# Output projection in blocks of 512 columns, with the mixers' steps in another order

### Which function is being tuned?

```python
h = layer_norm(x, ln_in_g, ln_in_b)                       # 256 tokens, D = 2048, f32
z = einsum("btd,dc->btc", h, w_in)                        # 2048 -> 4096
lru_x, lru_g, conf_v, conf_g = four quarters of z         # 1024 channels each
a_in  = causal_conv(lru_x, 4 taps)
r     = sigmoid(a_in @ w_a + b_a); i = sigmoid(a_in @ w_x + b_x)   # 16 heads of 64
log_a = -8 * r * softplus(-lambda)
a_out = gelu(lru_g) * scan(a = exp(log_a), u = sqrt(-expm1(2 * log_a)) * i * a_in)
b_c   = causal_conv(conf_v * sigmoid(conf_g), 31 taps)
b_out = silu(layer_norm(b_c, conf_ln_g, conf_ln_b))
mix   = einsum("btc,cd->btd", concat(a_out, b_out), w_out)         # 2048 -> 2048
h     = layer_norm(ALPHA * h + mix, ln1_g, ln1_b)
# top-1 of 4 groups, then top-2 of its 8 experts of 2048 -> 512 -> 2048, for each token
ffn   = sum over the 32 experts of weight * w_down(silu(h @ w_gate) * (h @ w_up))
out   = layer_norm(ALPHA * h + ffn, ln2_g, ln2_b)
```

### Which lines change?

The output projection works in four blocks of 512 columns; all four blocks take the conformer half first and then the recurrence half, each half of a block in two units of four channel tiles. The order of the chunks of the input projection changes, and the steps of the recurrence stand inside the 31-tap convolution of the third and fourth pair; gates, drive and gelu stay in PSUM. The split conformer output gets tiles of its own, and the part that multiplies the gelu comes after all four scans. After the second norm, TensorE turns the scaled activations back and ScalarE copies them out as the tokens, where GpSimd had multiplied by the gain and VectorE had added the shift. The upper part of the first weight unit is made ahead of the activations', the small gate weights are loaded after the first weight chunk, and two gathers in place of one stand ahead of the first expert piece.

```diff
-IN_ORDER = [("value", 0), ("gate", 0), ("value", 1), ("gate", 1), ("x", 0), ("g", 0), ("value", 2), ("gate", 2),
-            ("value", 3), ("gate", 3), ("x", 1), ("g", 1), ("x", 2), ("x", 3), ("g", 2), ("g", 3)]
-OUT_ORDER = [(0, 1), (1, 1), (0, 0), (1, 0)] + [(n, half) for n in range(2, OUT_CHUNKS) for half in (1, 0)]
-OUT_LAST = [2 * len(IN_ORDER) + OUT_ORDER.index((n, 0)) + 1 for n in range(OUT_CHUNKS)]
-OUT_BANK = (0, 6, 4, 2)
-LRU_BANK = (6, 6, 7, 6)
+IN_ORDER = [("value", 0), ("gate", 0), ("value", 1), ("gate", 1), ("x", 0), ("gate", 2), ("value", 2), ("gate", 3),
+            ("x", 1), ("value", 3), ("x", 2), ("x", 3), ("g", 0), ("g", 1), ("g", 2), ("g", 3)]
+OUT_ORDER = [(n, half) for half in (1, 0) for n in range(OUT_COLS)]
+OUT_LAST = [2 * (len(IN_ORDER) + OUT_ORDER.index((n, 0)) + 1) for n in range(OUT_COLS)]
+OUT_BANK = (6, 4, 0, 2)
+LRU_BANK = (6, 7, 6, 6)
...
-        conf_rstd = tmp(SEQ)
+        conf_rstd = psum[:, 7, 0:SEQ]
         lru_in = tmp(2, 2, SEQ + LRU_TAPS - 1)
         a_in = tmp(2, 2, SEQ)
-        gelu = tmp(2, 2, SEQ)
-        r_gate, i_gate, a_dec, a_sq, a_th, drive, state = (tmp(2, SEQ) for _ in range(7))
+        a_dec, a_sq = tmp(2, SEQ), tmp(2, SEQ)
+        rec_gate, in_gate = (psum[:, bank, :].rearrange("p (c t) -> p c t", c=2) for bank in (4, 5))
+        root, drive = a_sq, in_gate
...
+            for i, (n, half) in enumerate(OUT_ORDER):
+                load_chunk(len(in_cols) + i, raw_wide, w_out_v[:, half * CT:(half + 1) * CT, n * WIDE:(n + 1) * WIDE])
+                if i == 2:
+                    sp.wait_ge(state_ready, PAIRS)
                     sp.wait_ge(conf_done, 1)
-                if n >= 2:
-                    for half in range(n - 2, n - 1 if n < OUT_CHUNKS - 1 else early_halves):
-                        load_gu(FIRST_SLOT + half // 2, half // 2, 0, half % 2)
+                for piece in {2: (0,), 3: (1,), 4: (2,), 5: (3,), 6: (4, 5), 7: (6, 7)}.get(i, ()):
+                    if piece == 6:
+                        sp.wait_ge(w_used, 2 * len(in_cols) + OUT_CHUNKS)
+                    load_gu(FIRST_SLOT + piece // 2, piece // 2, 0, piece % 2)
...
-                if j == 2 * len(IN_ORDER) + 3:
-                    pool.wait_ge(mix_lo, 2)
-                    pool.dma_start(gain1, io["ln1_g"][0].partition_broadcast(P)).then_inc(gain_here[1], 16)
-                    pool.dma_start(shift1, io["ln1_b"][0].partition_broadcast(P)).then_inc(gain_here[1], 16)
-            pool.wait_ge(gain_here[1], 32)
-            for t in range(TT):
-                pool.wait_ge(norm_ready, t + 1)
-                pool.wait_ge(h2_turned, 4 * (t + 1))
-                nc.gpsimd.tensor_tensor(rows[:, t, :], rows[:, t, :], gain1, ALU.mult).then_inc(h2_gained, 1)
...
+            upper_w(0)
...
+                bank = chunk_bank("g", i)
+                nc.scalar.activation(bank, bank, ACT.Gelu_apprx_tanh).then_inc(gelu_ready, 1)
...
-            upper_halves(22, 23)
-            lru_take(1)
-            lru_root(0)
-            upper_halves(24, 25)
-            lru_gelu(1)
+            upper_halves(20, 22)
+            lru_take(2)
+            upper_w(23)
+            lru_gate(1)
+            upper_w(24)
+            lru_decays(1)
+            upper_w(25)
+            lru_root(1)
             upper_w(26)
-            lru_decays(1)
+            lru_take(3)
+            conf_square()
             upper_w(27)
-            lru_take(2)
-            upper_halves(28, 29)
-            lru_take(3)
-            lru_root(1)
-            conf_square()
+            conf_deviation()
+            lru_gate(2)
+            lru_decays(2)
+            upper_w(28)
+            lru_root(2)
+            upper_w(29)
+            conf_silu()
             upper_w(30)
-            lru_decays(2)
-            conf_deviation()
-            lru_root(2)
+            lru_gate(3)
             upper_w(31)
-            lru_gelu(2)
-            act.wait_ge(conf_normed, 1)
-            for c in range(CT):
-                ins = nc.scalar.activation(mix_t[:, CT + c, :], conv[:, c], ACT.Silu, bias=chan[:, R_CLB + c:R_CLB + c + 1],
-                                           scale=chan[:, R_CLG + c:R_CLG + c + 1])
-            ins.then_inc(conf_done, 1)
-            first_out = 2 * len(IN_ORDER)
-            upper_w(first_out)
             lru_decays(3)
-            upper_w(first_out + 1)
+            upper_w(32)
             lru_root(3)
-            lru_gelu(3)
-            for j in range(first_out + 2, first_out + 2 * OUT_CHUNKS):
+            upper_halves(33, 34)
+            for i in range(PAIRS):
+                lru_gelu(i)
+            for j in range(35, 2 * (len(IN_ORDER) + OUT_CHUNKS)):
                 upper_w(j)
...
+            def take_tokens(t):
+                for q in range(QUARTERS):
+                    act.wait_ge(h2_back, t * QUARTERS + q + 1)
+                    nc.scalar.copy(tokens[:, t, q * 512:(q + 1) * 512].rearrange("p (k m) -> p k m", k=KP),
+                                   psum[:, 4 + q, :].rearrange("p (m k) -> p k m", k=KP)).then_inc(h2_ready, 1)
+            take_tokens(0)
             act.wait_ge(exps_in, 1)
             nc.scalar.activation(rt[:, 480:490], rt[:, 470:480], ACT.Exp).then_inc(exps_ready, 1)
+            take_tokens(1)
...
+            def lru_out(i):
+                dve.wait_ge(gelu_ready, i + 1)
                 dve.wait_ge(state_ready, i + 1)
-                dve.wait_ge(gelu_ready, i + 1)
-                V.tensor_tensor(mix_t[:, 2 * i:2 * i + 2, :], state, gelu[:, b], ALU.mult).then_inc(lru_done, 1)
-            def split_mix(first, n):
-                part = (slice(None), slice(first, first + n))
-                V.tensor_copy(part_hi[part], mix_t[part]).then_inc(mix_hi, 1)
-                dve.wait_ge(mix_hi, mix_parts[0] + 1)
-                mix_parts[0] += 1
-                V.tensor_tensor(part_lo[part], mix_t[part], part_hi[part], ALU.subtract).then_inc(mix_lo, 1)
...
+            def conf_split():
+                dve.wait_ge(conf_done, 1)
+                V.tensor_copy(conf_hi, mix_t[:, CT:]).then_inc(conf_hi_ready, 1)
+                dve.wait_ge(conf_hi_ready, 1)
+                V.tensor_tensor(conf_lo, mix_t[:, CT:], conf_hi, ALU.subtract).then_inc(conf_lo_ready, 1)
...
             conf_conv(0)
             conf_conv(1)
             lru_conv(0)
-            conf_conv(2)
+            m = conf_conv(2, 0, 23)
             lru_drive(0)
+            lru_conv(1)
+            conf_conv(2, 23, CONF_TAPS, m)
+            m = conf_conv(3, 0, 8)
             lru_back(0)
-            lru_conv(1)
-            m = conf_conv(3)
+            m = conf_conv(3, 8, CONF_TAPS, m)
             dve.wait_ge(vec, m)
             V.tensor_copy(decay[:, 0, 0:1], conv[:, CT - 1, 0:1]).then_inc(conv_ready, 1)
             lru_drive(1)
-            lru_conv(2)
-            lru_back(1)
             dve.wait_ge(mean_ready, 1)
             for c in range(CT):
                 ins = V.tensor_tensor(conv[:, c], conv[:, c], psum[:, 6, 0:SEQ], ALU.subtract)
             ins.then_inc(centred, 1)
-            dve.wait_ge(centred, 1)
-            lru_conv(3)
+            lru_back(1)
+            lru_conv(2)
             lru_drive(2)
             dve.wait_ge(conf_root, 1)
             dve.wait_ge(centred, 1)
             for c in range(CT):
                 ins = V.tensor_tensor(conv[:, c], conv[:, c], conf_rstd, ALU.mult)
             ins.then_inc(conf_normed, 1)
+            lru_conv(3)
             lru_back(2)
-            dve.wait_ge(w_used, 2 * len(IN_ORDER))
-            dve.wait_ge(conf_done, 1)
-            split_mix(CT, CT)
+            conf_split()
             lru_drive(3)
             lru_back(3)
-            dve.wait_ge(lru_done, PAIRS)
-            split_mix(0, CT)
-            for n in range(OUT_CHUNKS - 1):
-                cols = slice(n * CHUNK, (n + 1) * CHUNK)
+            for i in range(PAIRS):
+                lru_out(i)
...
-            dve.wait_ge(gain_here[1], 32)
-            for t in range(TT):
-                dve.wait_ge(h2_gained, t + 1)
-                V.tensor_tensor(by_piece_step(tokens[:, t]), by_piece_row(rows[:, t]), by_piece_row(shift1), ALU.add).then_inc(h2_ready, 1)
...
-                project(i, conf_variance if (q, j) == ("g", 2) else None)
+                project(i, {("g", 0): conf_mean, ("g", 2): lambda: lru_gates(3)}.get((q, j)))
                 if i == 0:
                     turn_params()
-                if (q, j) == ("gate", 2):
+                elif (q, j) == ("gate", 3):
                     pe.wait_ge(gates_here, 16 * 8)
                     lru_gates(0)
-                elif (q, j) == ("g", 1):
+                elif (q, j) == ("x", 2):
                     lru_gates(1)
-                elif (q, j) == ("x", 3):
-                    conf_mean()
+                elif (q, j) == ("g", 0):
+                    conf_variance()
                     lru_gates(2)
-                elif (q, j) == ("g", 2):
-                    lru_gates(3)
```

(152 more changed lines are left out.)

100 lines of the change are left out of this document (45 added, 55 removed).

### What does the profiler show before the change?

How to read it: one execution, slowest core, us unless ns; L and a number is a source line. 1 busy time by engine, 2 the same in 40 slices (tenths; PEclk the granted TensorE clock), 3 DMA queues, 4 the chain that set the end, 5 groups by cost and what they waited for, 6 DMA issues and landing times.

```text
span 1338.0 us, 20114 instructions
## 1 busy us (share of the span) xinstructions
PE 1088.2 (81%) x8612; PEld 649.9 (49%) x8612; DVE 480.2 (36%) x938; ACT 253.8 (19%) x365; POOL 260.4 (19%) x86
## 2 busy tenths in 40 slices
PE   7999988599679986999588966766689977897663
PEld 4999988599643433453242422322244433343222
DVE  6695797711662131203333211211212131121225
ACT  2434546623310100010010100000010100010002
POOL 5877755667520000000000000000000000000001
PEclk9999989899979988999899987878889998998888
DMA  7565533478629999999999999999999999999997
GB/s 220 189 186 178 163 109 122 132 288 310 278 104 405 411 420 420 421 421 420 420 421 422 421 420 421 421 421 420 422 421 420 400 421 419 422 421 421 420 420 275
DMA packets 109082, 463.80 MB, mean 347 GB/s; under 512 B 7002, under 2 KB 56570, under 8 KB 59578
## 3 DMA queue, kind: packets, MB, share of 16 engines
q1 hardware_dynamic: 107808, 459.30, 86.0%
q0 software_dynamic: 672, 2.94, 0.7%
q10 hardware_dynamic: 507, 0.21, 0.1%
HBM read 460.32 MB, written 2.10 MB: 346 GB/s over the span
## 4 chain that ended last, share of the span: by engine, by line
PE 39%; SPq 31%; DMA 13%; DVE 9%; ACT 4%; issue 3%; POOL 0%; DVEq 0%; ACTq 0%
PE psum L1406 39%; SPq L465 20%; SPq L470 10%; DMA ring<-in_exp_w_up 8%; DMA ring<-in_exp_w_down 4%; DVE psum L996 2%; DVE scratch L1039 1%; DMA rows<-in_x 1%; DVE region L1240 1%; ACT w_hi L665 1%; DVE scratch L1037 1%; DVE scaling L1167 1%; DVE scratch L1080 1%; ACT turned L823 1%; SPq L496 1%
## 5 line engine op out<-in xcount | busy, mean ns | idle before, releaser
L1406 PE MATMUL psum<-ring,turned 128*32 128x256 f32 (+2 forms) x3584 | 366.3, 459 | 105.3 <-DMA ring<-in_exp_w_up 98.3
L1240 DVE TENSOR_TENSOR region<-region,psum 128x512 f32<-128x512 f32 x248 | 154.9, 683 | 527.7 <-PE psum L1406 527.7
L1406 PEld LDWEIGHTS psum<-ring,turned 128*32 128x32 f32 (+2 forms) x3584 | 150.3, 125 | 320.7 <-DMA ring<-in_exp_w_up 152.1
L595 POOL TENSOR_TENSOR w_lo<-w_raw,w_hi 128x2048 fp32r<-128x2048 f32 x48 | 224.2, 4676 | 103.1 <-ACT w_hi L665 103.1
L1406 PE MATMUL psum<-ring,rows 128*32 128x512 f32 (+3 forms) x1120 | 186.3, 649 | 50.6 <-DMA ring<-in_exp_w_down 44.8
L625 POOL TENSOR_TENSOR region<-region,ring 128x512 f32<-128x512 f32 x2 | 2.5, 1271 | 939.1 <-ACT region L890 939.1
L1406 PEld LDWEIGHTS psum<-ring,rows 128*32 128x32 f32 (+2 forms) x1120 | 51.4, 127 | 151.6 <-issue 99.2
L665 ACT CAST w_hi<-w_raw 128x2048 fp32r<-128x2048 f32 x48 | 91.5, 1908 | 150.4 <-PE psum L1406 148.4
L1406 PE MATMUL psum<-rows,turned 32*128 32x512 f32 (+3 forms) x560 | 102.4, 620 | 1.5 <-ACT rows L854 1.5
L1406 PEld LDWEIGHTS psum<-turned,scaling 128*128 128x128 f32 x704 | 85.6, 198 | 32.2 <-issue 23.8
L996 DVE SCALAR_TENSOR_TENSOR psum<-scratch,psum 128x256 f32<-128x256 f32 x248 | 97.9, 485 | 0.0
(11 more groups left out here) (209 smaller groups left out, 717.9 us busy)
## 6 DMA issues: line engine op xcount, KB each, us to landing
ring<-in_exp_w_gate SPq DMA_DIRECT2D x128, 1024.0 KB, 25.1
ring<-in_exp_w_up SPq DMA_DIRECT2D x128, 1024.0 KB, 26.9
ring<-in_exp_w_down SPq DMA_DIRECT2D x128, 1024.0 KB, 26.0
w_raw<-in_w_in SPq DMA_DIRECT2D x16, 2048.0 KB, 8.9
w_raw<-in_w_out SPq DMA_DIRECT2D x8, 2048.0 KB, 8.1
rows<-in_x SPq DMA_DIRECT2D x2, 1024.0 KB, 6.9
region<-in_ln_g POOLq DMA_DIRECT2D x1, 1024.0 KB, 8.6
region<-in_ln_b POOLq DMA_DIRECT2D x1, 1024.0 KB, 11.0
```

What stands on the lines that cost most here:

```text
L595: nc.gpsimd.tensor_tensor(split_part(w_lo, j), raw_part(j), split_part(w_hi, j), ALU.subtract).then_inc(w_lo_ready, 1)
L1240: V.tensor_tensor(dst, dst, psum[:, 4 + i, :], ALU.add).then_inc(added, 1)
L1406: return nc.tensor.matmul(dst, lhs, rhs, start=first, stop=last)
```

### How long did it take before?

| what | value |
|---|---|
| median of 3 runs (lowest to highest) | 1340.73 us (1340.45 to 1346.93) |
| the profiled execution: its time, its span | 1339.78 us, 1338.0 us |
| busy: TensorE, VectorE, ScalarE, GpSimd | 81%, 36%, 19%, 19% |
| moved by DMA, mean over the span | 463.80 MB, 347 GB/s |

### What was expected?

The prediction took the closing DMA stream of expert weights as the bound, so only time won ahead of it counts. Its terms, 13 + 4 + 10 + 8 = 35 us, gave 1306 us, range 1293 to 1321.

### Did it help?

The kernel now needs 3.7% less time.

The changed kernel takes 1293.32 us (median, 1293.06 to 1294.74) against 1343.49 us (1340.45 to 1346.93) of the kernel before, measured beside it: a ratio of 0.9628, 95% interval 0.9597 to 0.9659, some 50 us less. The four times of the kernel before lie in two groups, at 1340.5 to 1340.7 us and at 1346.2 to 1346.9 us, and its median stands between them; nothing here shows why. The two profiled executions (1339.78 and 1294.74 us) differ by 45.0 us of span (1338.0 and 1293.0), and it is these 45 us that the traces can place.

A forecast was written before the change was run, and what follows sets the result against it.

The forecast's parts named there:

- The rest is a stream of weights, so a gain ahead of it moves the end: Expert weights from 480 us: DMA engines stay busy, so time won before the first used expert piece moves the end equally.
- The wait between the projections and its slow restart go, 17 us: Between input and output projection: conformer blocks run before the recurrence's output is needed, saving 13 us, plus about 4 us restart.
- Wider matmuls save 10 us: Output projection: weight loads set the pace at 256 columns; 384 wide matmuls take 82 us where 768 took 92.
- The routing starts 8 us earlier: Routing: copies of ScalarE replace VectorE's shift addition of 10.9 us, so routing starts 8 us earlier.
- New waits in the input projection equal the old ones, so nothing is counted: Input projection, "g" chunks: new TensorE waits for the recurrence, some 8 us, match the old order's, so nothing counted.
- The start gains and loses 2 us: First weights split earlier, second gather ahead of the first expert piece: some 2 us each way.

### Why the prediction held, and where it was short

The forecast was 1306 us with 1293 to 1321 as the range; 1293.3 us was measured, inside it by 0.3 us. The direction and most places of the gains were right; the sum of 35 us was short of the measured 50.

The main cause of the outcome is that VectorE delivers earlier, so that TensorE no longer waits for it in the two projections. Before the change TensorE waited there 5.5 and 3.2 us for the short convolution, 2.3 us for a weight part behind ScalarE, which itself had waited for VectorE, and 9.6 us for the split of the recurrence's output. After it no wait for VectorE over 0.2 us is left. VectorE had been late because its instructions with both inputs in SBUF grew while GpSimd worked: just before the 9.6 us wait a product, two scans and a product took 13.6 us, where alone they took 2.6 us. The recurrence's gates and drive and the conformer's reciprocal deviation now lie in PSUM; with them back in SBUF the kernel took 1307.5 us, 14.2 us more. By estimate 4 to 6 us of that belong to a wait for PSUM banks that this run kept without need.

The new order of the chunks gives VectorE its third gate and value earlier: it starts on them at 107 us instead of 124 us. With them one chunk later the kernel took 1303.6 us, 10.3 us more. That run had also moved a recurrence chunk three places ahead, and the wait that it met, 7.5 us, was for that chunk's bank; so the share of the order by itself is not known.

- *The rest is a stream of weights, so a gain ahead of it moves the end.* Right: 43.4 us were won up to the first load after a used piece, and the span shrank by 45.0 us.
- *The wait between the projections and its slow restart go, 17 us.* Right in size: the output projection went from 107 to 86 us between its first and its last matmul group, 21 us, of which 5 us are the wider matmuls. The reason given was that all eight units of the conformer half can run before the recurrence's output is needed, and that is not what the kernel does, so the size came out partly by luck. Of the four column blocks, 0 to 3, TensorE may write block 1 only when all scans are done, as its PSUM banks hold the gates, and blocks 2 and 3 only when the recurrence's output is split, as theirs hold the gelu: four of the eight units run ahead of the output. The wait went because the output was early: its last split was done at 244 us, 18 us behind the first output matmul, instead of 269 us, 27 us behind. With scans as late as before (done 19 us behind the first output matmul) block 1, wanted 11 us behind that matmul, would by estimate have waited some 8 us. With both halves of a block together again only 3.9 us came back, with the recurrence early; with a late one this was not run.
- *Wider matmuls save 10 us.* Mis-sized: the term is 4 to 5 us. The prediction had the weight loads set the pace at 256 columns and took 512 columns at the bare 213 ns; they took about 227 ns. With each wide matmul cut in two the kernel took 1297.3 us, 4.0 us more.
- *The routing starts 8 us earlier.* Right: from the last output matmuls to the first gather it took 30.7 us before and 23.4 us after, 7.3 us less.
- *New waits in the input projection equal the old ones, so nothing is counted.* This step failed, and it holds most of what was missing: the input projection lost 13 us. The old waits for the short convolution (8.7 us), the slow matmuls behind the first of them (2.7 us) and the 2.3 us before the first output matmul make 13.7 us; they went, and the 8 us of new waits did not come. The prediction gives no rows for the new waits, and does not ask why a product of 512 columns took 5.06 us at one place and 0.68 us at another:

```profile
199.59 5.06 DVE L1031 TENSOR_TENSOR scratch<-scratch 128x512 f32<-128x512 f32 x1
225.07 0.68 DVE L1031 TENSOR_TENSOR scratch<-scratch 128x512 f32<-128x512 f32 x1
```

- *The start gains and loses 2 us.* The gain of 1.8 us came; from the first gather to the first load took 10.1 us before and 9.8 us after, so the second gather ahead of the first piece cost nothing.

VectorE's steps of the recurrence inside the long convolution, another part of the change, had no effect: with both convolutions whole again the kernel took 1293.4 us.

That GpSimd is what slows the SBUF operands was shown by leaving most of its subtraction out: with all operands in SBUF and GpSimd's instructions short the kernel took 1292.8 us, and the scans were back at 0.7 us each. The Trainium skill, "SBUF — State Buffer", section "Who interferes with whom", states the rule: a VectorE instruction with two SBUF inputs contends with a GpSimd instruction that reads SBUF; one with at most one SBUF input, outside the 2-port modes, does not. The traces agree: beside one GpSimd instruction each, the same eight products took 7.20 us with both inputs in SBUF and 2.74 us with one in PSUM.

Open: the split of the causes in the old order is not known, as they were undone in the new one, and two of the runs carried a wait of their own, as said. Of the 50 us between the medians the traces can place the 45 by which the two profiled executions differ. The routing's 7 us and the start's 2 us rest on the two traces alone.

### What carries over to other kernels?

Where one VectorE instruction has durations that differ several times over for the same shape, look at what GpSimd does in those moments and at where both inputs lie, before estimating a new order from the mean. When TensorE waits for a side chain, follow that chain back through every step that took longer than its shape takes elsewhere. When moving a chunk, move the copy that frees its bank as well: the 7.5 us wait above came from a copy left behind. Price a wider matmul as its columns plus what the narrow one takes beyond its own, here 13 ns for both widths.

### What did the runs show of the hardware?

- A VectorE product of 128x512 with both inputs in SBUF took 0.68 us alone and up to 5.06 us beside a GpSimd subtraction of 4.6 us; with one input in PSUM it took 0.69 us in both cases. A pair of scans took 1.27 us and up to 5.7 us, and with one input in PSUM 1.26 us.
- Which of the two had begun first mattered. VectorE's subtraction of 128x2048 with both inputs in SBUF, begun 0.5 us ahead of GpSimd's, kept its 2.29 us, and GpSimd's took 6.21 us instead of 4.6 us; begun 0.4 us behind it, VectorE's took 6.50 us.
- fp32r matmuls with a weight load each stood 120 ns apart at 256 columns and about 227 ns apart at 512, at a granted clock of 1.00: 13 ns above the 107 and 213 ns of their columns at 2.4 GHz in both cases. Whether the 13 ns belong to the load or to the matmul was not tried. The Trainium skill, "TensorE: Matmul & The Clock Gate", section "Back-to-back issue gap", has 2.5 ns above the columns for an isolated matmul, and about 131 ns at 512 columns for a stream of loads and matmuls; the measurement is above both.
- After a wait of 5.49 us eight matmuls of 256 columns took 3.78 us instead of 1.89 us, with a granted clock of 0.89 over the 30 us around them.
